# Gate b of a short convolution in matmuls of 32 columns, and two expert searches placed between the first groups of gathered rows

### What is the reference?

```python
p  = rms_norm(h) @ w_in                       # c_q | c_kv | k_rope | B | C | u
conv  = B * causal_depthwise_conv3(C * u)     # gates B and C, width 512
mixed = concat([rms_norm(attn), rms_norm(conv)])
h = h + mixed @ w_out

q  = x @ w_query                              # 8 heads, two halves of 128
s1, s2 = q[..., 0] . keys1, q[..., 1] . keys2 # 128 scores each
v1, i1 = top_k(s1, 16);  v2, i2 = top_k(s2, 16)
best, flat = top_k(v1[:, None] + v2[None, :], 16)
expert = i1[flat // 16] * 128 + i2[flat % 16]
gate = softmax(best)
out  = sum_k gate_k * gelu(u[expert_k] . x) * v[expert_k]
y = rms_norm(h + out)
```

### What was edited?

There are two edits. `conv_b` makes gate B in two matmuls of 32 stationary columns per slice, so that all four matmuls of a slice have 32. And the searches, query parts and choices of pairs 2 and 3 are placed between the first groups of rows: TensorE runs search 1, group 0, search 2, group 1, search 3, group 2 and on; VectorE runs choices 0 and 1, groups 0 and 1, choice 2, group 2, choice 3, group 3 and on.

```diff
                     pe.wait_ge(wconv_loaded[2][k // (KD // CONV_PARTS)], 16)
-                    mm(bank(3, 1)[0:TOK, :], x[:, k, HALO:OWN], w_conv[2][:, k, :], k == 0, k == KD - 1)
+                    for a in (0, QUAD):
+                        mm(bank(3, 1)[a:a + QUAD, :], x[:, k, HALO + a:HALO + a + QUAD], w_conv[2][:, k, :], k == 0, k == KD - 1)
...
             search(1)
-            search(2)
-
-            search(3)
-
-            for n in range(ROWS):
...
+            for n in range(len(GROUPS)):
+                add_rows(n)
+                if n < 2:
+                    search(n + 2)
...
+            take_query(1)
+            gate_of(0)
+            gate_of(1)
+            for n in range(len(GROUPS)):
+                if n in (2, 3):
+                    gate_of(n)
                 gelu_of(n)
                 diag_of(n)
+                if n < 2:
+                    take_query(n + 2)
...
             choose(0)
             choose(1)
-            choose(2)
-            for p in range(3):
-                invert_gate(p)
+            invert_gate(0)
+            invert_gate(1)
             dve.wait_ge(x2_done, 1)
-            dot_rows(0)
-            weigh(0)
-            choose(3)
-            for n in range(1, len(GROUPS)):
+            for n in range(len(GROUPS)):
                 dot_rows(n)
-                if n == 1:
-                    invert_gate(3)
+                if n in (3, 4):
+                    invert_gate(n - 1)
                 weigh(n)
+                if n in (1, 2):
+                    choose(n + 1)
```

More of the change, by code:

```diff
@@ L623, in _, with add_rows @@
             mm(bank(3, 0), gain_halves[:, HALF_D:], gain_halves[:, 0:HALF_D], True, True).then_inc(final_spread, 1)
-            search(1)
-            search(2)
-            search(3)
-            for n in range(ROWS):
[L631 to L637, removed]
+            def add_rows(n):
+                for i in range(*GROUPS[n]):
+                    pe.wait_ge(row_loaded[i % SLOTS], landed(i))
+                    pe.wait_ge(diag_ready, i + 1)
+                    for half in range(2):
+                        a = 64 * half
+                        at = D + HALF_D * half
+                        last = mm(bank(1, 0)[a:a + 64, :], w_diag[:, i % WSLOTS, :], ring[:, i % SLOTS, at:at + HALF_D], False, i == ROWS - 1)
+                    last.then_inc(v_added, 1)
+            search(1)
+            for n in range(len(GROUPS)):
+                add_rows(n)
+                if n < 2:
+                    search(n + 2)
             pe.wait_ge(out_squared, 1)
@@ L769, in diag_of @@
                     act(w_diag[:, i % WSLOTS, :], stacked_ident, ACT.Copy, scale=weight[:, p, j:j + 1]).then_inc(diag_ready, 1)
[L771 to L775, removed]
-            for p in range(3):
[L777 to L780, removed]
-            for n in range(1, len(GROUPS)):
+            take_query(0)
+            sc.wait_ge(final_spread, 1)
+            act(final_gain[:, :], bank(3, 0), ACT.Copy).then_inc(final_ready, 1)
+            take_query(1)
[4 more added lines that the diff above has]
+                    gate_of(n)
                 gelu_of(n)
                 diag_of(n)
+                if n < 2:
+                    take_query(n + 2)
             bring_table(ACT.Sqrt)
```

### What does the profiler show before the change?

One profiled execution on the slowest core, in us unless ns is written; L12 is line 12 of the kernel. 1 busy time (PEld: TensorE's weight loads), 2 busy tenths in 40 slices (PEclk: granted clock), 3 DMA queues, 4 the chain that ended last, 5 costly groups with the idle time before them and its releaser, 6 DMA issues.

```text
span 318.0 us, 2947 instructions; the slowest of 8 cores (302.9 to 318.0 us)
## 1 busy us (share of the span) xinstructions
PE 180.4 (57%) x992; PEld 85.6 (27%) x992; DVE 152.4 (48%) x455; ACT 63.9 (20%) x174; POOL 60.6 (19%) x68
## 2 busy tenths in 40 slices
PE   5999899999980168305529047037009009108573
PEld 1774345265660147202103012012003003003111
DVE  2635374323372039998984344343443344343451
ACT  2425324221210012324220020020011002003114
POOL 0000000000037500002705317107105404402000
PEclk9999999999997559855957659659657657857885
DMA  6999999649909999950899999999999999999950
GB/s 146 305 295 324 341 347 340 245 159 284 332 32 281 329 333 347 339 211 1 274 300 335 347 350 340 344 340 345 347 340 340 302 329 346 341 350 336 350 244 33
DMA packets 15651, 92.42 MB, mean 291 GB/s; under 512 B 2066, under 2 KB 3474, under 8 KB 6676
## 3 DMA queue, kind: packets, MB, share of 16 engines
q0 software_dynamic: 9216, 67.11, 61.9%
q1 hardware_dynamic: 6420, 25.12, 24.8%
HBM read 91.96 MB, written 0.26 MB: 290 GB/s over the span
## 4 chain that ended last, share of the span: by engine, by line
DMA 39%; PE 24%; DVE 18%; another core or an unknown queue 6%; SPq 6%; ACT 3%; issue 3%; POOL 0%; DVEq 0%; POOLq 0%
DMA ring<-experts,expert 34%; PE Q L339 23%; DVE ring L1067 8%; DMA w_conv<-w_conv 5%; SPq L294 2%; SPq L295 1%; DVE topi L1000 1%; SPq L302 1%; DVE topv L999 1%; ACT w_diag L645 1%; ACT acts L645 1%; DVE hit L1005 1%; DVE hit L1006 1%; PE Q L475 1%
## 5 line engine op out<-in xcount | busy, mean ns | idle before, releaser
L339 PE MATMUL Q<-ring,w_diag 128*64 128x512 f32 x256 | 73.1, 730 | 107.2 <-ACT w_diag L645 107.2
L1067 DVE CUSTOM_DVE_ANT_0 ring<-ring,Q 128x1024 f32<-128x1024 f32 x64 | 77.0, 1220 | 81.0 <-DMA ring<-experts,expert 81.0
L801 POOL DMA_INDIRECT ring<-experts,expert x64 | 60.4, 944 | 231.0 <-PE Q L339 128.6
L339 PEld LDWEIGHTS Q<-ring,w_diag 128*64 128x64 f32 x256 | 23.5, 169 | 155.3 <-issue 155.3
L645 ACT ACTIVATE acts<-dots,ss 128x8 f32<-128x8 f32 (+3 forms) x11 | 3.3, 299 | 127.6 <-DVEq L1070 127.6
L339 PE MATMUL Q<-w_conv,x 128*64 128x512 f32 (+1 forms) x80 | 26.4, 610 | 1.3 <-DMA w_conv<-w_conv 1.3
L645 ACT ACTIVATE w_diag<-small_t,weight 128x64 f32<-128x64 f32 x64 | 18.0, 339 | 18.9 <-PE Q L339 15.5
L339 PE MATMUL Q<-wq,hT 128*64 128x128 f32 x256 | 19.1, 299 | 0.0
L339 PE MATMUL Q<-w_first_t,x 128*128 128x160 f32 (+2 forms) x96 | 16.4, 352 | 1.8 <-DVE x L831 1.8
L339 PEld LDWEIGHTS Q<-wq,hT 128*64 128x64 f32 x256 | 15.4, 150 | 2.9 <-issue 2.1
L339 PEld LDWEIGHTS Q<-w_first_t,x 128*128 128x128 f32 (+1 forms) x96 | 11.6, 186 | 8.0 <-issue 7.8
(11 more groups left out here) (183 smaller groups left out, 177.6 us busy)
## 6 DMA issues: line engine op xcount, KB each, us to landing
wq<-w_query SPq DMA_DIRECT2D x4, 2048.0 KB, 19.2
w_conv<-w_conv SPq DMA_DIRECT2D x12, 512.0 KB, 15.0
x<-x_cols SPq DMA_DIRECT2D x8, 264.0 KB, 7.5
w_out_conv<-w_out SPq DMA_DIRECT2D x1, 2048.0 KB, 23.9
w_out_att<-w_out SPq DMA_DIRECT2D x1, 2048.0 KB, 25.3
w_first_t<-w_first SPq DMA_DIRECT2D x8, 208.0 KB, 7.6
ring<-experts,expert POOLq DMA_INDIRECT x64, 23.6
w_uq_t<-w_uq SPq DMA_DIRECT2D x1, 768.0 KB, 13.1
```

The costliest lines, as they stand in the source:

```text
L339: return nc.tensor.matmul(out, lhsT, rhs, start=start, stop=stop)
L801: nc.gpsimd.indirect_dma_start(ring[:, n % SLOTS, :], None, experts_d, bass.IndirectOffsetOnAxis(ap=expert[:, p, j:j + 1], axis=0)).then_i ...
L1067: V.tensor_tensor_reduce(out=ring[:, i % SLOTS, 0:D], in0=ring[:, i % SLOTS, 0:D], in1=Q[0][:, :], scale=1.0, scalar=0.0, op0=ALU.mult, op ...
```

### How fast was the old version?

| | us |
|---|---|
| median of 3 timed runs | 318.46 (318.32 to 318.73) |
| the profiled execution | 319.79 |
| its span, slowest core (core 3) | 318.0 |
| spans of die 0, cores 0 to 3 | 312.3, 317.2, 312.7, 318.0 |
| spans of die 1, cores 4 to 7 | 305.4, 303.1, 302.9, 304.3 |

### What was expected?

Core 3, the slowest, was taken as bound by its row transfers, with 13.3 us lost in a hole before row 14. Its span 318.0 - 8.8 - 9.3 = 299.9, plus 1.8, minus 1.3, gave 300.4 us; range 294.5 to 309.5.

### What happened to the run time?

Faster: a run takes 5.6% less time than it did.

The changed kernel took 299.99 us (median of 10 runs, 299.20 to 300.99) against 318.39 before in the same runs (317.01 to 320.21, 10 runs): a ratio of 0.9438, interval 0.9411 to 0.9466. The predicted time was 300.4. The profiled execution took 299.6 us. An execution can fall into a slower state, in which the cores of one die show a lower clock; all ratios here compare executions outside it.

A forecast was written before the change was run, and what follows sets the result against it.

The forecast's parts named there:

- Part 1: Gate b on TensorE: four matmuls of 32 columns share the array, 0.885 us a slice instead of 1.98; gain 8.8 us.
- The two of 64 as the measure for four of 32: Gate b's slice: four matmuls of 32 take what a pair of 64 columns takes, 0.885 us.
- Part 2: Order of searches and rows: row 14 asked for earlier on core 3, gain 9.3 us; nothing on core 5.
- slow restart of 1.6 us: Core 3's row stream, the 16 us behind the hole at 305 GB/s instead of 340: 1.6 us assumed to remain.
- What is late next: TensorE and ScalarE behind group 0: search 2 takes 7.4 us, row 22 is asked for at 147; costed at nothing.
- rival B: Searches 2 and 3, close to GpSimd's requests: late signals return, 16.8 us more in search 2; 308 or 316 us; chance 0.09.
- the cover of 11 us: Row stream on core 3: rows 14 to 21 in flight until 158, row 22 asked for at 147.
- Copies of search 2 or 3 with idle times near 8 us: ScalarE's copies in the later searches: a sign that would show part 2 wrong.
- A: Gate b: four matmuls of 32 run only two by two, part 1 falls to 0.2 us; 309.0 us; chance 0.14.
- D: `conv_b`: the four matmuls go one at a time, 4.0 us a slice, slower at 325.4 us; chance 0.05.
- E: Whole kernel: no change, A together with B or C, 318 us; chance 0.03.
- C: Row stream: limited chip-wide, core 3 keeps its hole in another form, part 2 gives nothing; 309.7 us; chance 0.05.

The follow-up runs named there:

- gate b alone: Against the kernel before: gate b in matmuls of 32 columns, searches and choices in the old order; 314.23 us beside 322.04.
- the order alone: Against the changed kernel: gate b's old widths back, new order of searches, choices and groups kept; 313.56 us, ratio 0.9718 to the kernel before.
- the wait in the kernel before: Against the kernel before, neither edit made: GpSimd asks for rows 4 to 13 only when search 1 has scored; 316.79 us against 318.94, ratio 0.9952.
- both behind group 1: Against the changed kernel: searches 2 and 3 both behind group 1 on TensorE, their copies there on ScalarE; 304.98 us, ratio 0.9548 to the kernel before.
- with the wait: Against the changed kernel: GpSimd asks for rows 4 to 13 only when search 1 has scored; 303.27 us, on another chip 299.76 beside 301.18 without.

### Why the prediction came out right

The time was 0.4 us off, and its two terms lay 0.2 and 1.0 us from what was measured, the second too small. That the sum came so close is in part luck. Core 3's span was put at 299.9 us and is 297.8: 1.3 us shorter by a shift ahead of gate b that no edit made, 1.0 by the stream, and 0.2 longer by gate b. The last step of the sum then missed the other way: the median was put 1.3 us under the profiled execution and stood 0.4 over it (299.99 and 299.6). Point by point:

- **The bound.** That the kernel before loses 13.3 us on one die alone is borne out by the two edits apart: gate b alone left the dies apart, the order alone brought them together.
- **Part 1, 8.8 us a core: mis-sized by 0.2.** The first gather is 9.9 us earlier, but 1.3 of that was there ahead of gate b (the matmul before it starts at 40.72 instead of 42.05), which is no effect of the edit. Gate b's own share is 8.6 on core 3: the first piece went from 4.83 to 2.86 us and gave 1.97 rather than 2.2. It is not the late softmax that the prediction had named: the 0.84 us in brackets at 45.15 stand at the end of the second piece too (52.59), where nothing is waited for, and the matmuls run through to 45.15. What fits is the change of width. A slice of `conv_cu`, of 64 columns, stands right ahead of this piece; it had the width of gate B's first matmul before and has another now. So the two slices save four passes but only two changes of width, by the estimates above 4 x 0.43 + 2 x 0.13 = 1.98; the second piece, three slices, saves six passes and five changes, 3.23, and measured 3.24. Core 5's span was put at 294.3 and is 293.0: its first gather is 8.9 us earlier (90.9 to 82.0), and its stream 1.0 shorter, for which the prediction had nothing.
- **The two of 64 as the measure for four of 32**: right, and for the reason given (tiles of equal width share fully).
- **Part 2, 9.3 us: mis-sized, 10.3 measured.** The step that failed is the slow restart of 1.6 us "left in": of it 0.3 is left. Row 14 was put at 130.5 and came at 129.43; the engines stood nearly empty from 130 to 133, a hole of 2.4 us as computed.
- **What is late next.** Search 2 was put at its old 7.4 us and took 11.6; row 22 was put at 147 and came at 149.79. The step that kept search 2 at its old pace was wrong, and rival B's mechanism was right at the chance of 0.09 that it had. But B's price counted the full lateness of search 1, 16.8 us, for search 2. What came was 4.2 and the cover of 11 us took it, leaving about 8 (149.8 against 158). So the time held by the cover and not by the absence of the lateness.
- **One sign misfired.** "Copies of search 2 or 3 with idle times near 8 us" was to show part 2 wrong. They came with 10.35 and 11.49 us, and part 2 gave more than was forecast. An idle time in brackets also holds the time in which nothing was wanted; search 2's length (11.6 for 7.4) is the better measure.
- **Rivals A, D and E** fall by slices of 0.90 us. C falls as part 2 gave 10.3 us: the streams took 206.2 us on core 3 and 202.7 on core 5 at once.
- **In the experiments** several bands were missed (in part by another chip's longer streams), and two theories failed, both for one reason: the late search was thought to be a trouble of search 1 alone. It follows the requests (the wait in the kernel before), and it makes two searches in a row longer than the rows in flight (both behind group 1).

### What carries over to other kernels?

In this kernel column tiles of one width share TensorE fully, and tiles of different widths not at all: there, try splitting the wide one, even if this means more instructions. When a ring of transfers feeds a loop, find what stands between the last choice of rows and the first slot that comes free, and move all that isn't needed for it behind; what is moved must fit, one piece at a time and with its worst length, into the transfers in flight. And before taking a delay away by a wait, ask which work will stand beside the held-back requests.

### What did the runs show of the hardware?

- In gate b, at a granted clock of 1.00, a pass of 512 moving columns takes 0.43 to 0.45 us, whether one of 64 columns, two of 64, two, three or four of 32 run together; an estimated 0.13 us goes to each change of width.
- On one die, and in no profiled run on both, the steps of a search come late while GpSimd asks for rows back to back (1.21 us apart) beside it: in search 1 ScalarE's copy behind the finished matmuls of TensorE (9 us), in searches 2 and 3 matmuls of TensorE too (gaps of 0.5 to 1.2 us). Search 1, 6.3 us where nothing is late (7.2 to 7.4 on some cores at a lower clock), took 21 to 24, and search 2 took 4 to 12 us more than on the other die or before. Some late copies come while the requests go on (94.94 and 108.74). In four places the late copy came 1.3 to 3.9 us after the last request had ended: in the changed kernel at 103.08 (requests until 99.2) and 141.53 (139.4), with the wait at 89.52 (88.2), in the kernel before with the wait at 117.35 (115.3).
- Not all work beside the requests is hit: TensorE's additions of rows, beside which GpSimd asks as well, run at 1.1 to 1.2 us a row on both dies. Which die it is was not the same on all chips: cores 0 to 3 on the first, cores 4 to 7 on the three others. In two timed runs without a trace cores 2 and 3 were some 10 us longer as well while cores 4 to 7 were long (319.4 and 316.5 us in a run of the kernel before, 315.4 and 312.6 in one with the wait, both at a clock of 0.73 to 0.74). Why it is one die, and what holds the steps of the search, no run here shows; that stays open.
